# Moving a head's attention steps in a hand-planned stream of weights: the join with the cached keys, squares, maxima, exponentials and copies some steps later

## Chip, cores and metric

The kernel runs as one program on the 8 cores of one Trainium2 chip. The time is the device time in us of the slowest core, from one launch of all eight. No core talks to another: each owns 74 rows of the output and reads all weights itself, so that the slowest core is the time. Engines are named as the profile does: PE (TensorE), PEld (its weight loads), DVE (VectorE), ACT (ScalarE), POOL (GpSimd), SP (SyncE, which here issues nearly all transfers).

## The reference

One layer of a hybrid of attention and convolution, in float32, for 512 new frames of one stream and 64 frames of another, which has 1024 cached keys and values per head:

```python
h = _rmsnorm(x, norm_g) * (1 + scale[:, None]) + shift[:, None]      # scale, shift, gate from silu(c) @ w_ada
z = einsum('btd,de->bte', h, w_in)                                   # 2048 -> 11272
q, k, v, f_logit, g_a, glu_in, g_b, m_a, m_b = split(z)
q = _rmsnorm(q, q_g); k = _rmsnorm(k, k_g)                           # per head, 8 heads of 128
attn = softmax(q k^T * scale + F_q - F_k, causal) v                  # F: running sum of log_sigmoid(f_logit + b_f)
y_a = attn * silu(g_a)
u = ga_lin * sigmoid(ga_gate)                                        # from glu_in
y_b = silu(_layernorm(depthwise_causal_conv31(u))) * silu(g_b)
merged = sigmoid(m_a) * (y_a @ w_oa) + sigmoid(m_b) * (y_b @ w_ob)
x = x + gate[:, None] * (merged @ w_out)
```

It returns the two streams' x, their keys, values, log forgets and the last 30 inputs of the convolution.

## The kernel before

**Tiling.** A core holds a window of 512 frames, of which the last 74 are its own. Keys and values are worked out for the whole window, everything else for the own frames. Cached keys (`past_k`, 512 KB a head) and values (`past_v`, 576 KB a head) come by DMA, one head at a time into one buffer each. On the cores of the new stream they are zeros; the same instructions run everywhere.

**The stream of weights.** All weights come as a list `STREAM` of 338 pieces of up to 128 x 1024 floats (512 KB), through a ring of 12 slots (`RING`, tile `w_raw`, issued by SP in `load_piece`). The first 80 pieces (`FIRST`) are those of `w_ada` and head 0's keys and values. After them come chunks of the own frames' projections (q, the attention's gate ga, glu's gl and gg, gb, the merge gates ma and mb), the keys and values of heads 3 to 7 (`kv`, with heads 0 to 2 dealt with in the first part), and half pieces' worth of the gate's product (`gate`), mixed by `make_plan`. float32 is multiplied in three passes of a rounded high part and the rest: ACT makes `w_hi` (L724), DVE `w_lo` (L937), up to 8 pieces ahead of PE, and PE multiplies hi by hi, hi by lo and lo by hi: 6 matmuls of 512 columns for a chunk's piece (L1493), 24 for one of keys or values (L1474). The gate's pieces are not multiplied on PE; DVE adds them up (L950). `w_hi` has eight buffers, so a helper reaches its list of a step only about when PE is done with the step before.

**The plan.** What is not a piece of the stream is a stage, put at a step of the stream by `make_plan` (L96 to L315), which adds up PE's estimated time (`busy`) and finds the step with `follows(us, n)` (the first at which so many us of PE's work have passed since the start of step n) and `begins(us, n)` (the same from its end). Each engine has its own list; within a step PE first multiplies the piece and then does the step's stages. The lists are in-order, and stages wait for each other by semaphores.

For head t, with its lines: `k_square` (ACT squares k, L854, high part) and `k_square_low` (DVE, L1126, `sq_lo`); `k_sum` (PE, L1386 and L1387, sums of squares by a matmul with ones); `k_root` (ACT); `k_norm` (DVE, L1133); `k_join` (DVE, L1138 and L1139: waits for `past_k` and adds the cached keys that the window shares); `scores` (PE, L1393 to L1407); `past_k` of head t+1 (SP, L597, waits for the scores); `score_max` (DVE, L1143, L1144); `exp` (ACT, L870); `turn v` (PE, transposes of v, L1353) and `v_tok` (DVE, L1152, adds cached values, waits for `past_v`); `turn_probs` (PE, L1414); `values` (PE, L1426, waits for the `k_sum` and `attend` that used its bank); `past_v` of head t+1 (SP, L601); `attend` (DVE, L1167, `y_a`). `turn q`, `turn u` and `turn gb` (PE, L1358, tile `nat`) transpose the chunks; they share one PSUM bank with `turn v`, so each waits until the one before it has been read. `k_sum` and `values` share a bank (`B_AV`) too. POOL runs the 31 taps of the convolution (L694, L700), from some 283 us on.

Of the kernel before, what the change touches and what calls it, by code (L numbers as in the profile page):

```python
# [69 lines left out]
HC = CW // P  # L70
# [25 lines left out]
def make_plan():  # L96
# [49 lines left out]
    def at(engine, n, *stage):  # L146
        stages[engine].setdefault(n, []).append(stage)

    def pe(n, us, *stage):
        at("pe", n, *stage)  # L150
        busy[n] += us

    def ended(n):
        return sum(busy[:n + 1])

    def begins(us, n):

        m = n + 1
        while m < len(stream) - 1 and ended(m - 1) < ended(n) + us:
            m += 1  # L160
        return m

    def follows(us, n):

        m = n
        while m < len(stream) - 1 and ended(m) < ended(n - 1) + us:
            m += 1
        return m


    n = first + 1
    pe(n, 1, "turn", "f", 0)
    at("dve", n + 1, "forget_z")
    n = begins(0.5, n)
    at("act", n, "forget_exp")
    n = begins(4, n)
    at("dve", n, "forget_log")
    n = follows(6, n)
    pe(n, 2, "forget_sums")
    at("dve", n + 1, "bias")  # L180
    n = begins(1.5, n)
    at("act", n, "bias_high")
    n = begins(1, n)
    at("dve", n, "bias_low")
    bias = follows(4, n)
    at("sp", n + 2, "store_logf", 0)

    queries, gated = {}, {}
    for name, c in [u[1:3] for u in stream if u[0] == "chunk" and u[3] == 0]:
        n = where["chunk", name, c, PIECES - 1]  # L190
        if name == "q":
            at("act", n + 1, "q_square", c)
            n = begins(1, n)
            at("dve", n, "q_sums", c)
            n = begins(1, n)
            at("act", n, "q_root", c)
            at("dve", n, "q_norm", c)
            n = follows(10, n)
            pe(n, 0.3, "turn", "q", c)
            at("act", n + 1, "q_cols", c)  # L200
            queries[c] = follows(2.5, n + 1)
        if name == "ga":
            at("act", n + 1, "sigmoid", "ga", c)
            at("dve", begins(2.5, n), "attn_gate", c)
            gated[c] = begins(2.5, n)
        if name == "gg":
            at("act", n + 1, "sigmoid", "gg", c)
            at("dve", n + 1, "glu", c)
            n = follows(8.5, n + 1)
            pe(n, 0.3, "turn", "u", c)  # L210
            at("dve", n + 1, "conv_in", c)
            at("act", n + 2, "conv_tail", c)
            if c:
                at("sp", n + 3, "store_conv", c)
        if name == "gb":
            at("act", n + 1, "sigmoid", "gb", c)
            n = begins(2.5, n)
            at("dve", n, "conv_gate", c)
            n = follows(4, n)
            pe(n, 0.3, "turn", "gb", c)  # L220
            at("act", n + 1, "gate_cols", c)
        if name in ("ma", "mb"):
            at("act", n + 1, "merge_gate", name, c)

    start, squares, b, d = first + 1, first + 1, bias, first
# [3 lines left out]
    def keep(h, v, n):  # L229

        if h < H:
            if v or h >= later_keys:
                n = max(n, where["kv", h, v, KT // KV_K - 1])
            at("act", n + 1, "keep_kv", h, v)
            kept[h, v] = n + 2

    for t in range(H):
        n = max(squares, kept.get((t, 0), first))
        at("act", n, "k_square", t)
        at("dve", start, "select", t)  # L240
        n = begins(2.5 if t else 0.6, n - 1)
        at("dve", n, "k_square_low", t)
        n = follows(7 if t else 2.4, n)
        pe(n, 0.5, "k_sum", t)
        at("act", n + 1, "k_root", t)
        n = max(begins(3, n), start)
        at("dve", n, "k_norm", t)
        squares = n + 1
        keep(t + HEADS0, 0, n)
        n = begins(0.5, n)  # L250
        at("dve", n, "k_join", t)
        at("sp", n + 2, "store_k", t)
        at("sp", max(kept.get((t, 1), first), n), "store_v", t)
        b = max(follows(6 if t else 3, n), queries[t // HC], bias, follows(2, d + 1))
        pe(b, 2.3, "scores", t)
        at("sp", b + 1, "past_k", t + 1)
        at("dve", b + 1, "score_max", t)
        e = begins(2, b)
        at("act", e, "exp", t)
        n = max(begins(0, b) if t else first + 12, kept.get((t, 1), first), begins(5, d))  # L260
        for m in chunk_turns:
            if m <= n < follows(4.5, m):
                n = follows(4.5, m)
        pe(n, 0.5, "turn", "v", t)
        at("dve", n + 1, "v_tok", t)
        keep(t + HEADS0, 1, n + 1)
        n = max(follows(6, e), n + 1)
        pe(n, 0.6, "turn_probs", t)
        at("act", n + 1, "turned_probs", t)
        at("dve", n + 1, "probs_inverse", t)  # L270
        d = max(follows(8, n + 1), gated[t // HC])
        pe(d, 2.0, "values", t)
        at("sp", d + 1, "past_v", t + 1)
        at("dve", d + 1, "attend", t)
        start = b + 1

    n = max(follows(3, d + 1), where["chunk", "ma", 0, 0])
    pe(n, 0.5, "turn_attended")
    at("act", n + 1, "attended_high")
    at("dve", begins(1, n), "attended_low")  # L280
    n = where["chunk", "ma", 2, 1]
    at("dve", n, "channel_tiles", 0)
    n = follows(4, n)
    pe(n, 0.2, "channel_sum", 0)
    at("dve", n + 1, "centre")
    n = begins(2.5, n)
    at("act", n, "ln_square")
    n = begins(1.5, n)
    at("dve", n, "channel_tiles", 1)
    n = follows(4, n)  # L290
    pe(n, 0.2, "channel_sum", 1)
    at("act", n + 1, "ln_root")
    n = begins(2, n)
    at("dve", n, "ln_scale")
    n = begins(1, n)
    at("act", n, "ln_silu")
    n = begins(4, n)
    at("dve", n, "conv_branch")
    n = begins(0, n)
# [3 lines left out]
    for j in range(KT // HC):  # L303
        n = where[(("pb", 1, 1), ("pa", 2, 1), ("pb", 2, 1), ("pa", 3, 1))[j]]
        pe(n, 0.9, "gate_sum", j)
        at("act", n + 1, "gate_row", j)
        n = where["pb", j, H // CK - 1]
        at("dve", n + 1, "merge", j)
        n = follows(6, n + 1)
# [5 lines left out]


STREAM, PLAN = make_plan()
STEPS = len(STREAM) + 2
RAW_ONLY = ("ada", "gate")
# [1335 lines left out]
```

## Time and profile before

| | us |
|---|---|
| median of 3 timed runs (lowest, highest) | 633.09 (632.55, 633.29) |
| the profiled execution, its time | 636.94 |
| its span, slowest core (core 6) | 635.2 |
| spans of the cores 0 to 7 | 633.1, 629.8, 629.7, 631.2, 632.0, 629.4, 635.2, 628.3 |
| busy in the span: PE, PEld, DVE, ACT, POOL | 590.5, 398.2, 469.9, 368.0, 184.2 |
| DMA: packets, mean rate | 192.53 MB, 303 GB/s |

The profile is of one execution, which took 3.85 us more than the median. Starts and durations are us from the span's start. A matmul of 512 columns is shown with some 0.39 us, but a new one starts every 0.23 us: rates are read from starts. Three parts follow each other: up to about 162 us `w_ada` and the first keys and values, then the pieces 80 to 209 (the last is head 7's values, on core 6 done at 427.1 us), then the merge gates, the two output products and `w_out`.

### The profile page before, as it was taken

What the parts mean: (1) busy time and instruction counts of PE and PEld (TensorE: products, weight loads), DVE (VectorE), ACT (ScalarE), POOL (GpSimd) and SP (SyncE); (2) the same over time, 40 slices, a digit from 0 to 9 for tenths busy, and PEclk for the clock granted to TensorE, in tenths of its full rate; (3) what the DMA queues carried; (4) which work ended last, traced back from release to release, by engine and by line L of the source; (5) the groups of instructions that cost most, each with busy time, mean ns of one, the idle gap of its engine ahead of it and who ended that gap; (6) DMA issues with size and microseconds to landing.
All of it is one profiled execution on the core that took longest, in us unless ns stands there. A gap on an engine that the chain in (4) does not pass through costs nothing.

```text
span 635.2 us, 8514 instructions; the slowest of 8 cores (628.3 to 635.2 us)
## 1 busy us (share of the span) xinstructions
PE 590.5 (93%) x3142; PEld 398.2 (63%) x3142; DVE 469.9 (74%) x496; ACT 368.0 (58%) x467; POOL 184.2 (29%) x147
## 2 busy tenths in 40 slices
PE   5359999999999999989999999999999989899986
PEld 4135666667576777757777777776566656556553
DVE  2523333337688867779799986997999978989884
ACT  4423333337657646563754574864966996676762
POOL 2000000000000000089999806999970001100000
PEclk9679999999999999989999999999999989899999
DMA  8999999999999999998999999979999999999993
GB/s 216 316 335 317 328 334 322 329 332 326 322 309 304 227 336 300 308 276 269 281 300 304 322 292 275 333 256 240 327 318 327 338 317 326 309 332 325 338 334 125
DMA packets 56937, 192.53 MB, mean 303 GB/s; under 512 B 9966, under 2 KB 10350, under 8 KB 56383
## 3 DMA queue, kind: packets, MB, share of 16 engines
q1 hardware_dynamic: 56896, 191.99, 95.2%
q8 instruction: 25, 0.41, 0.3%
q14 instruction: 16, 0.13, 0.1%
HBM read 190.62 MB, written 1.34 MB: 302 GB/s over the span
## 4 chain that ended last, share of the span: by engine, by line
PE 58%; DMA 27%; DVE 5%; SPq 4%; ACT 3%; issue 2%; ACTq 0%; DVEq 0%
PE ps L1493 23%; DMA w_raw<-in_w 22%; PE ps L1474 13%; PE ps L1300 5%; DMA past_k<-in_past_k 5%; PE ps L1510 5%; DVE w_lo L937 4%; PE ps L1426 3%; PE ps L1407 2%; PE ps L1524 2%; SPq L628 2%; ACT w_hi L724 2%; PE ps L1271 1%; SPq L577 1%; ACT L715 1%
## 5 line engine op out<-in xcount | busy, mean ns | idle before, releaser
L937 DVE TENSOR_TENSOR w_lo<-w_raw,w_hi 128x1024 fp32r<-128x1024 f32 (+1 forms) x240 | 317.7, 1355 | 73.3 <-ACT w_hi L724 71.8
L724 ACT ACTIVATE w_hi<-w_raw 128x1024 fp32r<-128x1024 f32 (+1 forms) x240 | 245.6, 1048 | 139.3 <-DMA w_raw<-in_w 92.4
L694 POOL TENSOR_TENSOR taps<-ext,conv_w 128x296 f32<-128x296 f32 x62 | 78.4, 1267 | 292.9 <-DVE ext L1108 288.4
L1493 PE MATMUL ps<-w_hi,h_hi 128*74 128x512 f32 (+1 forms) x288 | 117.1, 406 | 3.1 <-DVE w_lo L937 3.0
L1493 PE MATMUL ps<-w_lo,h_hi 128*74 128x512 f32 (+1 forms) x288 | 114.1, 396 | 0.0
L1493 PE MATMUL ps<-w_hi,h_lo 128*74 128x512 f32 (+1 forms) x288 | 113.9, 395 | 0.0
L700 POOL TENSOR_TENSOR acc<-taps,acc 128x296 f32<-128x296 f32 x58 | 94.1, 1623 | 0.0
L1493 PEld LDWEIGHTS ps<-w_hi,h_hi 128*74 128x74 f32 (+1 forms) x288 | 43.3, 150 | 28.5 <-DVE w_lo L937 7.7
L1493 PEld LDWEIGHTS ps<-w_lo,h_hi 128*74 128x74 f32 (+1 forms) x288 | 43.3, 150 | 24.1 <-issue 1.1
L1474 PE MATMUL ps<-h_hi,w_hi 128*128 128x512 f32 x144 | 56.7, 394 | 0.0
L1493 PEld LDWEIGHTS ps<-w_hi,h_lo 128*74 128x74 f32 (+1 forms) x288 | 43.5, 151 | 20.4 <-issue 0.7
L1474 PE MATMUL ps<-h_hi,w_lo 128*128 128x512 f32 x144 | 56.2, 390 | 0.0
L1474 PE MATMUL ps<-h_lo,w_hi 128*128 128x512 f32 x144 | 56.1, 390 | 0.0
L1300 PE MATMUL ps<-h_hi,w_hi 128*128 128x512 f32 x112 | 46.0, 411 | 0.0
L950 DVE SCALAR_TENSOR_TENSOR gate_acc<-w_raw,c_silu,gate_acc 128x1024 f32<-128x1024 f32 x30 | 44.6, 1488 | 0.0
L1271 PE MATMUL ps<-w_raw,c_pad 128*32 128x256 f32 x512 | 36.1, 406 | 8.7 <-DMA w_raw<-in_w 8.6
L1300 PE MATMUL ps<-h_hi,w_lo 128*128 128x512 f32 x112 | 43.9, 392 | 0.0
L1300 PE MATMUL ps<-h_lo,w_hi 128*128 128x512 f32 x112 | 43.8, 391 | 0.0
L979 DVE TENSOR_TENSOR h_lo<-x_t,h_hi 128x512 fp32r<-128x512 f32 x16 | 11.0, 689 | 35.1 <-PE ps L1310 32.7
L762 ACT ACTIVATE x_t<-x_t,shift_s,scale_c 128x448 f32<-128x448 f32 x16 | 12.1, 755 | 39.5 <-DVE scale_c L1001 39.5
L1271 PEld LDWEIGHTS ps<-w_raw,c_pad 128*32 128x32 f32 x512 | 15.1, 116 | 28.8 <-DMA w_raw<-in_w 16.5
L1474 PEld LDWEIGHTS ps<-h_hi,w_hi 128*128 128x128 f32 x144 | 27.1, 188 | 5.8
(196 smaller groups left out, 745.3 us busy)
## 6 DMA issues: line engine op xcount, KB each, us to landing
w_raw<-in_w SPq DMA_DIRECT2D x322, 512.0 KB, 10.2
w_raw<-in_w_kv SPq DMA_DIRECT2D x16, 448.0 KB, 12.3
past_v<-in_past_v SPq DMA_DIRECT2D x8, 576.0 KB, 7.3
x_t<-in_x SPq DMA_DIRECT2D x4, 1024.0 KB, 12.4
past_k<-in_past_k SPq DMA_DIRECT2D x8, 512.0 KB, 10.2
x_own<-in_x_own SPq DMA_DIRECT2D x4, 128.0 KB
out_y<-y_out SPq DMA_DIRECT2D x4, 128.0 KB
ext<-in_state SPq DMA_DIRECT2D x1, 416.0 KB, 10.9
```

Of the source, the lines that this page charges most:

```text
L628: sp.dma_start(dst[:], a[name]).then_inc(const_in, 16)
L694: pool.tensor_tensor(taps[:, w % 2], ext[:, four, w:w + OWN], conv_w[:, four, w:w + 1].broadcast_to([P, HC, OWN]), ALU.mult).then_inc(conv ...
L700: pool.tensor_tensor(acc[:] if w < W else cv[:, four], taps[:, (w - 1) % 2], acc[:] if w > 1 else conv_w[:, four, W:W + 1].broadcast_to([P ...
L724: act.activation(w_hi[:, s % PARTS, 0:w], w_raw[:, n % RING, 0:w], ACT.Copy).then_inc(hi_ready, 1)
L937: dve.tensor_tensor(w_lo[:, n % RING, 0:w], w_raw[:, n % RING, 0:w], w_hi[:, s % PARTS, 0:w].bitcast(F32), ALU.subtract).then_inc(lo_ready, 1)
L950: ins = dve.scalar_tensor_tensor(out=dst, in0=w_raw[:, n % RING], scalar=c_silu[:, k:k + 1], in1=dst, op0=ALU.mult, op1=ALU.add)
L1271: mm = pe.matmul(ps[TC * j:TC * (j + 1), B_SS, 0:2 * P], c_pad[:, CK * q + kk], w_raw[:, n % RING, 2 * P * j:2 * P * (j + 1)], start=(q == ...
L1300: mm = pe.matmul(ps[:, j], w[:, P * j:P * (j + 1)], x[:, k], start=(k == 0 and m == 0), stop=(k == KT - 1 and m == 2))
L1426: mm = pe.matmul(ps[0:OWN, B_AV, 0:P], p_t[0:n, j], v_tok[:, j] if j < ST else past_v[0:n, j - ST], start=(j == 0), stop=(j == KEY_T - 1))
L1474: mm = pe.matmul(ps[:, B_KV], w[:, P * kk:P * (kk + 1)], x[:, k], start=(k == 0 and m == 0), stop=(k == KT - 1 and m == 2))
L1493: mm = pe.matmul(ps[0:WIN - first, chunk_bank(name, c)], x[:, k, first:WIN], w[:, CW * kk:CW * (kk + 1)], start=(k == 0 and m == 0), stop= ...
L1510: mm = pe.matmul(ps[0:OWN, 2 * (j % 2) + b], x[:, k], w[:, CW * kk:CW * (kk + 1)], start=(k == 0 and m == 0), stop=(k == H - 1 and m == 2))
```

## The change

Only `make_plan` is changed, so that the same instructions stand in another order.

```diff
@@ q
             at("dve", n, "q_sums", c)
+            n = begins(3, n)
+            at("act", n, "q_root", c)
             n = begins(1, n)
-            at("act", n, "q_root", c)
             at("dve", n, "q_norm", c)
-            n = follows(10, n)
+            n = follows(8, n)
             pe(n, 0.3, "turn", "q", c)
@@ u
-            at("act", n + 2, "conv_tail", c)
+            at("act", n + 5, "conv_tail", c)
@@ for t in range(H)
         n = max(begins(3, n), start)
         at("dve", n, "k_norm", t)
-        squares = n + 1
+        squares = n + 3
         keep(t + HEADS0, 0, n)
-        n = begins(0.5, n)
+        n = max(begins(0.5, n), start + 7 if t else 0)
         at("dve", n, "k_join", t)
         at("sp", n + 2, "store_k", t)
         at("sp", max(kept.get((t, 1), first), n), "store_v", t)
-        b = max(follows(6 if t else 3, n), queries[t // HC], bias, follows(2, d + 1))
+        b = max(follows(6 if t else 3, n), queries[t // HC], bias, follows(4, p + 1) if t else 0)
         pe(b, 2.3, "scores", t)
         at("sp", b + 1, "past_k", t + 1)
-        at("dve", b + 1, "score_max", t)
-        e = begins(2, b)
+        at("dve", b + 2, "score_max", t)
+        e = begins(3, b)
         at("act", e, "exp", t)
...
         pe(n, 0.6, "turn_probs", t)
+        p = n
...
-    at("act", n + 1, "attended_high")
-    at("dve", begins(1, n), "attended_low")
+    at("act", n + 3, "attended_high")
+    at("dve", begins(1, n + 2), "attended_low")
```

The scores of a head were held until the values of the head before were multiplied (`follows(2, d + 1)`); now they follow its transposed probabilities (`p`), so that scores(t+1) stand before values(t). `start` is the step behind the scores of the head before. The steps that come out, before and after:

| stage | heads 0 to 7 before | after |
|---|---|---|
| scores (PE) | 101, 117, 131, 145, 159, 173, 187, 215 | 105, 120, 133, 148, 162, 176, 189, 214 |
| values (PE) | 115, 129, 143, 157, 171, 185, 199, 229 | 122, 136, 150, 164, 178, 192, 204, 229 |
| turn v (PE) | 92, 120, 136, 148, 162, 176, 192, 216 | 92, 128, 142, 156, 170, 184, 198, 215 |
| k_join (DVE), heads 1 to 7 | 104, 120, 134, 148, 162, 183, 211 | 113, 128, 141, 156, 170, 185, 210 |
| past_k (SP), heads 1 to 7 | 102, 118, 132, 146, 160, 174, 188 | 106, 121, 134, 149, 163, 177, 190 |
| past_v (SP), heads 1 to 7 | 116, 130, 144, 158, 172, 186, 200 | 123, 137, 151, 165, 179, 193, 205 |
| k_sum (PE), heads 4 to 7 | 137, 152, 178, 205 | 143, 157, 178, 204 |

turn q(1) goes from step 152 to 157 and turn q(0) from 96 to 102; `v_tok(3)` from 149 to 157; `score_max(3)` from 146 to 150 and `exp(3)` from 149 to 151; `attend(4)` from 172 to 179; `conv_tail(0)` from 135 to 138; `attended_high` from 233 to 235 and `attended_low` from 234 to 236. From line 210 on the changed kernel's lines are two higher (L937 is L939, L1386 is L1388, and so on).

**DVE, the third head's turn to the fourth.** `kn<-kn,past_k` is `k_join(3)`, `sq_lo` the squares of head 4, `y_a` `attend(1)`, `stat_max` `score_max(2)`, `v_tok` that of head 2. Before:

```order
L1143 TENSOR_REDUCE stat_max<-ps 74x1
L1144 TENSOR_SCALAR stat_neg<-stat_max 74x1
L1122 TENSOR_SCALAR sel<-ones,sel_col 128x74
L1133 SCALAR_TENSOR_TENSOR kn<-kv_raw,qk_g,sq 128x512
L937 TENSOR_TENSOR w_lo<-w_raw,w_hi 128x1024 x2
L1108 TENSOR_TENSOR ext<-ext,ps 128x416
L1139 TENSOR_TENSOR kn<-kn,past_k 128x448
L1126 TENSOR_TENSOR sq_lo<-sq,sq_hi 128x512
L937 TENSOR_TENSOR w_lo<-w_raw,w_hi 128x1024
```

Now:

```order
L1169 SCALAR_TENSOR_TENSOR y_a<-ps,stat_inv,y_a 74x128
L939 TENSOR_TENSOR w_lo<-w_raw,w_hi 128x1024
L952 SCALAR_TENSOR_TENSOR gate_acc<-w_raw,c_silu,gate_acc 128x1024
L1128 TENSOR_TENSOR sq_lo<-sq,sq_hi 128x512
L939 TENSOR_TENSOR w_lo<-w_raw,w_hi 128x1024 x2
L1141 TENSOR_TENSOR kn<-kn,past_k 128x448
L939 TENSOR_TENSOR w_lo<-w_raw,w_hi 128x1024
L952 SCALAR_TENSOR_TENSOR gate_acc<-w_raw,c_silu,gate_acc 128x1024
L1154 TENSOR_TENSOR v_tok<-ps,past_v 128x512
```

The squares' low part stood right behind the join and now stands ahead of it; the maxima (`stat_max`) no longer stand close before it, and `v_tok` follows three rows behind the join.

**PE, the turn of q(1).** `nat` are the transposes of q(1), `probs` those of head 3's probabilities, `sq_hi` and `sq_lo` k_sum(5). Before:

```order
L1414 MATMUL ps<-ident,probs 64x74
L1493 MATMUL ps<-w_hi,h_hi 74x512
L1493 MATMUL ps<-w_hi,h_lo 74x512
L1493 MATMUL ps<-w_lo,h_hi 74x512
...
L1358 MATMUL ps<-ident,nat 128x74 x4
L1386 MATMUL ps<-sq_hi,ones_r 128x512
L1387 MATMUL ps<-sq_lo,ones_r 128x512
```

Now:

```order
L1476 MATMUL ps<-h_hi,w_hi 128x512
L1476 MATMUL ps<-h_lo,w_hi 128x512
L1476 MATMUL ps<-h_hi,w_lo 128x512
L1360 MATMUL ps<-ident,nat 128x74 x4
L1416 MATMUL ps<-ident,probs 128x74 x8
L1416 MATMUL ps<-ident,probs 64x74
L1388 MATMUL ps<-sq_hi,ones_r 128x512
L1389 MATMUL ps<-sq_lo,ones_r 128x512
```

A piece of values (L1476, 24 matmuls, the end of it is shown) stands directly ahead of the transposes, where two chunk pieces and the probabilities' transposes stood.

**PE, values(4).** Before, followed by a chunk's piece:

```order
L1474 MATMUL ps<-h_hi,w_lo 128x512
L1426 MATMUL ps<-v_tok,p_t 74x128 x4
L1426 MATMUL ps<-past_v,p_t 74x128 x5
L1493 MATMUL ps<-w_hi,h_hi 104x512
L1493 MATMUL ps<-w_hi,h_lo 104x512
L1493 MATMUL ps<-w_lo,h_hi 104x512
```

Now:

```order
L1428 MATMUL ps<-v_tok,p_t 74x128 x4
L1428 MATMUL ps<-past_v,p_t 74x128 x5
L1388 MATMUL ps<-sq_hi,ones_r 128x512
L1389 MATMUL ps<-sq_lo,ones_r 128x512
L1495 MATMUL ps<-w_hi,h_hi 104x512
```

k_sum(6) (L1388, L1389), which stood behind another piece, stands between the values and the next piece. At values(6) and k_sum(7) it is the same.

## Rows read from the trace of the kernel before

**Rows 1.** Windows of core 6: us, busy us (instructions) per engine, clock, DMA share, GB/s.
```profile
162.20:427.10 264.90, 260.91 (x1273) 190.95 (x1270) 222.12 (x216) 160.13 (x208) 129.84 (x92) 0.99 0.96 297
427.10:625.00 197.90, 189.10 (x830) 114.99 (x830) 176.76 (x158) 143.83 (x162) 50.02 (x34) 0.98 0.98 316
425.00:430.00 5.00, 5.00 (x24) 3.60 (x23) 4.79 (x5) 2.16 (x3) 4.84 (x4) 1.00 0.25 82
```

**Rows 2.** Cores: span and mean granted clock of cores 4 and 6.
```profile
core 4: 632.0 us, clock 0.981
...
core 6: 635.2 us, clock 0.979
```

**Rows 3.** Waits on cores 4 and 6, 200 to 427 us: total us, times, longest.
```profile
PEld ps L1386 <- DVE sq_lo L1126: 2.0, 2, 1.1
...
PEld ps L1386 <- DVE sq_lo L1126: 3.4, 3, 2.5
```

**Rows 4.** Chain of waits of core 6, 259 to 284 us: start, us, what.
```profile
263.86 10.94 DMA past_k<-in_past_k
...
275.93 1.30 DVE sq_lo L1126
```

**Rows 5.** PE timelines of core 6 (three rows), core 0, core 4: start, us, [idle before].
```profile
277.28 0.50 PE L1386 MATMUL ps<-sq_hi,ones_r 128*128 128x512 f32 x1 [2.36 <-DVE sq_lo L1126]
...
277.90 0.63 PE L1493 MATMUL ps<-w_hi,h_hi 128*74 128x512 f32 x1
...
281.26 0.39 PE L1493 MATMUL ps<-w_lo,h_hi 128*74 128x512 f32 x1
...
276.68 0.50 PE L1386 MATMUL ps<-sq_hi,ones_r 128*128 128x512 f32 x1 [1.56 <-DVE sq_lo L1126]
...
278.02 0.50 PE L1386 MATMUL ps<-sq_hi,ones_r 128*128 128x512 f32 x1 [0.95 <-DVE sq_lo L1126]
```

**Rows 6.** DVE timeline of core 2 (the last row from a shorter window).
```profile
270.80 0.98 DVE L1139 TENSOR_TENSOR kn<-kn,past_k 128x448 f32<-128x448 f32 x1 [2.33 <-DMA past_k<-in_past_k]
...
272.94 1.70 DVE L937 TENSOR_TENSOR w_lo<-w_raw,w_hi 128x1024 fp32r<-128x1024 f32 x1
...
277.97 0.68 DVE L1152 TENSOR_TENSOR v_tok<-ps,past_v 128x512 f32<-128x512 f32 x1
...
290.53 0.33 DVE L1167 SCALAR_TENSOR_TENSOR y_a<-ps,stat_inv,y_a 74x128 f32<-74x128 f32 x1
...
315.56 1.70 DVE L950 SCALAR_TENSOR_TENSOR gate_acc<-w_raw,c_silu,gate_acc 128x1024 f32<-128x1024 f32 x1
```

**Rows 7.** PE timeline of core 2.
```profile
270.61 0.60 PE L1353 MATMUL ps<-ident,kv_raw 128*128 128x128 f32 x4
...
300.79 0.74 PE L1414 MATMUL ps<-ident,probs 74*128 74x74 f32 x9
301.33 0.44 PE L1493 MATMUL ps<-w_hi,h_hi 128*74 128x512 f32 x1
...
302.76 0.42 PE L1358 MATMUL ps<-ident,nat 74*128 74x74 f32 x4
...
303.52 0.40 PE L1493 MATMUL ps<-w_hi,h_hi 128*74 128x512 f32 x1
...
306.30 0.40 PE L1474 MATMUL ps<-h_hi,w_hi 128*128 128x512 f32 x1
...
311.77 1.03 PE L1426 MATMUL ps<-v_tok,p_t 128*74 128x128 f32 x8
```

**Rows 8.** Lines of DVE on core 2, 225 to 268 us, then 275 to 360 us.
```profile
L937 DVE TENSOR_TENSOR w_lo<-w_raw,w_hi 128x1024 fp32r<-128x1024 f32 x15 | 18.2, 1221 | 7.9 <-ACT w_hi L724 7.9
...
L937 DVE TENSOR_TENSOR w_lo<-w_raw,w_hi 128x1024 fp32r<-128x1024 f32 x32 | 50.9, 1616 | 1.1 <-ACT w_hi L724 1.1
```

**Rows 9.** Costliest groups, core 6: the product on POOL.
```profile
L694 POOL TENSOR_TENSOR taps<-ext,conv_w 128x296 f32<-128x296 f32 x62 | 78.4, 1267 | 292.9 <-DVE ext L1108 288.4
```

**Rows 10.** Tile past_v, core 6: its transfers.
```profile
DMA to landing us min/median/max: 6.9/7.3/11.2
```

## The prediction

> **What bounds the kernel now.** I read busy time by stretch first, then the spans of the cores, then PE's waits, then the chain through the longest one.
>
> From 427.1 us on, core 6 moves 316 GB/s with its DMA engines busy for 98% [rows 1]. The DMA engines rest at 425 to 430 us (share 0.25, all slots of the weights' ring are full or their transfers not yet released), when PE ends the last piece of head 7's values; from there each landing sets the pace, and neither the bytes nor their order change. So this last part is as long after the change as before it, and all that counts is when PE ends that piece. Up to there PE sets the pace: it is busy for 260.9 of 264.9 us, and every idle us of PE moves the end by as much.
>
> The cores differ just there: core 6 takes 635.2 us, core 4 632.0 us [rows 2]. PE of core 6 waits 3.4 us in three places for `sq_lo`, core 4 2.0 us in two [rows 3]. The chain of core 6 shows why [rows 4]: `past_k` of head 3 is issued at 263.86 us, behind the weights in the queue, and lands 10.94 us later; `k_join(3)` waits for it on DVE, and `sq_lo` of head 4, next in DVE's list, is done at 277.23 us, which k_sum(4) on PE waits for. Of that gap of 2.36 us a second cost follows [rows 5]: the eight matmul pitches from 277.90 to 281.26 us take 3.36 us, where at the usual 0.23 us they take 1.84. The granted clock is at 1.2 GHz there, after 2.36 us without work. A gap of 1.56 us on core 0 brought the same, one of 0.95 us on core 4 did not. So core 6 has lost 3.4 + 1.5 = 4.9 us.
>
> **What the change takes away.** `k_join(t)` stands seven steps behind the issue of `past_k(t)` and no longer two, and the squares' low part stands ahead of it. In these seven steps PE does one piece of keys or values (306.30 to 311.77, 5.47 us) and four chunk pieces (six pitches of 0.23 us each, 1.38 us), 11.0 us and the transposes, against the landing's 10.94 us [rows 7, 4]. What is left of a late landing holds DVE only and no longer a `sq_lo`. So the waits for `sq_lo` go: core 6 comes to 635.2 - 4.9 = 630.3 us, core 4 to 630.0 us. The slowest is then at **630.3 us**. This is the largest gain that I see; the least is what core 4 loses, 2.0 us.
>
> **What it adds, first place: turn q(1).** In step 157 PE now turns v(3), multiplies one piece of values and then turns q(1), which must wait until DVE's `v_tok(3)` has read the same PSUM bank. It had the same wait before, with one piece more, two chunk pieces and the scores' transposes in between. DVE is full here. Take core 2, which had no stall:
> - DVE: from `k_join(3)` at 270.80 us to the end of the gate product at 315.56 + 1.70 = 317.26 us are 46.5 us, with one wait of 1.1 us [rows 6, 8]. Before `attend(1)`, at which DVE now waits for PE, it has by the new list already done the two lows and the gate product from 272.94 to 277.97 us: minus 5.0. `attend(1)` itself comes in: plus 0.3. All else up to `v_tok(3)` is the same. The wait of 1.1 us was one for a w_hi behind the squares, which now stand three steps later: minus 1.1; the new place of the exponentials ahead of a w_hi gives some of it back, estimated at 0.3, and the hand-over from PE at 0.2. That is 41.2 us from the end of values(1) to the end of `v_tok(3)`.
> - PE: from 270.61 us (end of the keys' piece) to 311.77 us are 41.2 us [rows 7]. Of these the transposes of the probabilities (300.79 to 301.33, 0.5 us) and turn q with k_sum (302.76 to 303.52, 0.8 us) now come behind. PE is ready after 39.9 us.
>
> So PE waits 41.2 - 39.9 = **1.3 us**. The bounds: 0 (the w_lo run at 1.22 us each and not at 1.62 [rows 8], which would give DVE 5 us back), and 2.4 us (the wait of 1.1 us stays). The clock: 1.3 us lie between the 0.95 us that cost nothing and the 1.56 us that cost 1.5 [rows 5]; it is nearer to the latter, and since every core gets this wait it is enough that one of the later ones pays: **1.5 us** (0 to 1.6).
>
> DVE's speed next to GpSimd is one place to weigh a rule. The rows say: 1.22 us for a w_lo before the convolution, 1.62 us while it runs [rows 8]. The Trainium skill (SBUF — State Buffer, Who interferes with whom) says that a VectorE instruction with both inputs in SBUF contends with a GpSimd one that reads SBUF, and that the loser blocks for the whole instruction. As a mechanism of this kernel (rival 5): a product on POOL takes 1.27 us [rows 9], and each of 14 w_lo before `v_tok(3)` would lose all of it instead of the 0.4 us that I count; 12 us more. That the mean rises by 0.4 us speaks against it.
>
> **Second place: k_sum(6) and k_sum(7).** values(4) and k_sum(6) now stand in one step (178), values(6) and k_sum(7) in another (204), on the same PSUM bank, so PE must wait in between for `attend`, one step later in DVE's list. If DVE is on time, that is a 0.33 us instruction [rows 6], 0.05 us back to PE (277.23 to 277.28 [rows 4, 5]), and an estimated 0.2 us until the product has left the pipeline: 0.6 us each, **1.2 us** in all, bounds 0.4 and 2.0. I take DVE to be on time, since the wait at turn q(1) gives it 1.3 to 2.8 us.
>
> **What costs nothing.** values(t) now comes behind scores(t+1), so past_v(t+1) is issued some 7 steps later, right behind values(t). It lands after 7.3 us at the median, 11.2 at most [rows 10]. Between `attend(2)` and `v_tok(3)` DVE's list has four w_lo of 1.62 us [rows 8], two gate products of 1.70, `sq_lo` of 1.30 and the join of 0.98 [rows 6, 4], 12.2 us: hidden. Before the convolution they are shorter (four w_lo of 1.22 us alone save 1.6) and a landing near the maximum shows. A late one costs DVE what it is late (rival 3). The last past_v goes from step 200 to 205 and so into the DMA engines' idle time at 425 to 430 us [rows 1]; without that cover its 0.6 MB would cost 1.9 us at 316 GB/s. The stores of k and v follow `k_join` on SP's queue as before and wait for nothing else. q_root, q_norm and turn q(0), scores(0) and all of head 0 move by 3 to 7 steps, with head 7's steps fixed by its weights, so nothing is queued behind them at the end. ScalarE loads as many tables as before. `attended_high` and `attended_low` come two steps later in the part bound by landings, and their users some 40 pieces after: nothing.
>
> [...] The rows' 7 to 11 us stand behind the weights in the queue and are what counts.
>
> **Sum**, on the profiled execution: 635.2 - 4.9 + 1.3 + 1.5 + 1.2 = 634.3 us, 0.9 us less. That execution took 636.94 us, 3.85 us over the median of 633.09 us. I move the median by the same: **632.2 us**. About 0.2% (1.3 us) is what a measurement of this kernel can tell from no change.
>
> **Rivals.** Each time is the span less 635.2 plus 633.09, rounded.
> 1. DVE keeps up: the stall at turn q(1) stays under 0.95 us, say 0.5 us, and the clock at 2.4 GHz. For it: the wait for w_hi may vanish and `v_tok` and the like are short; against: DVE busy but for 1.1 us from 270.80 us on. 630.3 + 0.5 + 1.2 = 632.0, so 629.9 us. Chance 0.30.
> 2. No new wait at all shows: 630.3, so 628.2 us. Against it is the list itself, which puts k_sum(6) right behind values(4). 0.08.
> 3. Slower: the wait for past_k becomes one for past_v. If `v_tok(2)` to `v_tok(4)` each hold DVE by 2 us, it comes 6 us later to `attend(4)`, on which k_sum(6) waits. It decides from the 3 us on that I take PE's three heads to leave DVE. Price: 3 us at k_sum(6) and 1.5 us of clock on top of the forecast: 638.8, so 636.7 us. For it: landings of up to 11.2 us; against: the median of 7.3. 0.14.
> 4. Slower: in the timed executions, 3.85 us shorter, past_k lands sooner and the slowest core has only core 4's 2.0 us to lose. Then the gain is 2.0 and the new waits cost 4.0: 635.1 us. 0.10.
> 5. Slower: each w_lo blocks for a whole product of POOL, as worked out above: 12 us on top, 644 us. 0.02.
> The forecast has 0.36, and of its own spread (630.9 to 634.5) two thirds lie within 0.2%.
>
> **Numbers.** Faster by over 0.2%: 0.29 of rival 1, 0.08, and 0.06 of the forecast, 0.43. Within: 0.24 of the forecast, 0.01 of rival 1 and 0.03 of rival 4, 0.28. Slower: 0.14 and 0.02 of rivals 3 and 5, 0.07 of rival 4 and 0.06 of the forecast, 0.29. The range 629.2 to 636.9 leaves out rival 2, rival 5 and the far ends of 1 and 3.
>
> **What would show it.** No idle time of DVE before the join of `kn` with `past_k` in heads 3 to 5, or no `sq_lo` behind it; PE idle before the transposes of `nat` of q(1), ended by `v_tok`, near 1.3 us on all eight cores, and matmuls of 0.63 us behind it; PE idle of 0.4 to 0.6 us before two of the `sq_hi` matmuls, ended by `y_a`; the last part, from the end of head 7's values to the end, as long as before; the cores within 3 us of each other. Wrong it is if DVE idles before `v_tok` in the convolution's time, if k_sum(6) waits over 1 us, or if the last part changes its length.

## The result: slower by 1.7%

The changed kernel takes 643.11 us (median of 4 runs, 642.52 to 644.11), the kernel before in the same session 632.82 us (630.77 to 633.29): a ratio of 1.0171, with a 95% interval of 1.0144 to 1.0197. Forecast were 632.2 us and a range up to 636.9. The prediction was wrong in sign and in size. (In the sessions of the experiments some executions were disturbed; all ratios below compare the undisturbed ones, so that a ratio and not a median is given.)

**Cores.** The profiled execution of the changed kernel took 644.11 us. Spans and mean granted clocks, to be held against [rows 2]:

```profile
core 0: 637.7 us, clock 0.978
core 1: 633.4 us, clock 0.981
core 2: 642.4 us, clock 0.972
core 3: 631.8 us, clock 0.980
core 4: 632.1 us, clock 0.977
core 5: 640.3 us, clock 0.972
core 6: 637.6 us, clock 0.977
core 7: 633.7 us, clock 0.978
```

Core 2, which had no stall before and 629.7 us, is the slowest now; core 6 comes to 637.6 from 635.2 us. No core is under the 630.3 us at which I expected the slowest without new waits.

**Where the time went.** The waits of PE and DVE on core 2 between 280 and 370 us (total, times, longest):

```profile
DVE w_lo L939 <- ACT w_hi L726: 12.7, 6, 4.7
...
PE ps L1360 <- DVE v_tok L1154: 4.8, 1, 4.8
...
PE ps L1388 <- DVE y_a L1169: 3.5, 1, 3.5
```

`sq_lo` is no longer among them, which stood in [rows 3]. Two others have come, at just the two places of the forecast, turn q(1) and k_sum(6). PE's timeline of core 2 around both and at k_sum(7) (start, us, in brackets the idle time before):

```profile
317.54 0.76 PE L1360 MATMUL ps<-ident,nat 74*128 74x74 f32 x4 [4.83 <-DVE v_tok L1154]
...
320.15 0.63 PE L1495 MATMUL ps<-w_hi,h_hi 128*104 128x512 f32 x1
...
322.71 0.40 PE L1495 MATMUL ps<-w_hi,h_hi 128*104 128x512 f32 x1
```
```profile
368.49 0.77 PE L1388 MATMUL ps<-sq_hi,ones_r 128*128 128x512 f32 x1 [3.49 <-DVE y_a L1169]
...
374.06 0.40 PE L1495 MATMUL ps<-w_lo,h_hi 128*104 128x512 f32 x1
```
```profile
425.71 0.47 PE L1388 MATMUL ps<-sq_hi,ones_r 128*128 128x512 f32 x1 [0.53 <-DVE y_a L1169]
```

Turn q(1) waits 4.83 us, k_sum(6) 3.49 us, k_sum(7) 0.53 us: 8.85 us. Behind the first two the clock is at 1.2 GHz: matmuls of 0.63 us stand where 0.39 us is usual, up to 322.71 and 374.06 us. From 317.54 to 322.71 us are 5.17 us for work that takes 2.78 at 2.4 GHz (1.40 from turn q(1) to the first piece, as core 7 shows in the last section, and six pitches of 0.23), so 2.4 us are lost; behind k_sum(6), 5.57 us stand for 3.08 (k_sum 0.55 and eleven pitches of 0.23), another 2.5 us. Together 13.7 us, on a core whose span grew by 12.7. In the window row of core 2 around the first wait the granted clock is 0.81 in the mean, and the DMA engines, to which PE gives no slots back, are busy for 58% only (columns as in [rows 1]):

```profile
312.00:330.00 18.00, 13.17 (x57) 9.08 (x56) 13.31 (x12) 8.47 (x13) 17.44 (x16) 0.81 0.58 185
```
Over all cores turn q(1) waits 2.8 to 5.9 us, k_sum(6) 0.53 to 3.49, k_sum(7) 0.53 on every one.

**Why DVE was late there.** The first chain of waits of core 2 that leads to turn q(1), and the one that leads to k_sum(6):

```profile
288.35 8.52 DMA w_raw<-in_w
...
296.89 1.07 ACT w_hi L726
...
297.98 0.04 DVE w_lo L939
...
315.18 1.70 DVE gate_acc L952
316.88 0.61 DVE v_tok L1154
...
317.54 0.76 PE ps L1360 x4
```
```profile
352.13 9.90 DMA w_raw<-in_w
...
362.06 1.07 ACT w_hi L726
...
368.08 0.27 DVE y_a L1169
...
368.49 0.77 PE ps L1388
```

A slot of the ring is given back, the next weights take 8.52 us to land, ACT makes `w_hi`, and from 297.98 us on DVE works without a break of over 0.3 us through its list up to `v_tok(3)`, done at 317.49 us. PE had been ready at 312.71. This transfer held DVE up by 0.12 us only: DVE has had no longer break than 0.24 us since 285.98, so up to turn q(1) it was full.

At k_sum(6) a transfer of 9.90 us stands at the head of the chain, and `y_a` of `attend(4)` at its end, but on this core DVE was not full. Between the two places it stood in five waits for `w_hi`, 11.2 us in all, while in the kernel before it is busy for 45.93 of the 46 us from 318 to 364. The first and longest of the five I put down to PE's own stand, which gave no slots back: from 320 to 324 us the DMA engines move nothing (DVE's row, then the window row).

```profile
323.99 1.71 DVE L939 TENSOR_TENSOR w_lo<-w_raw,w_hi 128x1024 fp32r<-128x1024 f32 x1 [4.69 <-ACT w_hi L726]
```
```profile
320.00:324.00 4.00, 4.00 (x13) 2.73 (x13) 0.01 (x1) 3.94 (x8) 3.81 (x6) 0.66 0.00 0
```

`attend(4)` stands in DVE's in-order list behind the `w_lo` whose weights came late, and starts 3.0 us after values(4) ended. In DVE's own timeline of core 2 up to turn q(1) the two things stand that my sum had left out:

```profile
262.32 1.23 DVE L939 TENSOR_TENSOR w_lo<-w_raw,w_hi 128x1024 fp32r<-128x1024 f32 x1 [2.63 <-ACT w_hi L726]
...
275.31 0.34 DVE L1169 SCALAR_TENSOR_TENSOR y_a<-ps,stat_inv,y_a 74x128 f32<-74x128 f32 x1
...
285.98 1.80 DVE L939 TENSOR_TENSOR w_lo<-w_raw,w_hi 128x1024 fp32r<-128x1024 f32 x1 [1.52 <-ACT w_hi L726]
...
306.14 1.71 DVE L952 SCALAR_TENSOR_TENSOR gate_acc<-w_raw,c_silu,gate_acc 128x1024 f32<-128x1024 f32 x1
307.77 3.47 DVE L939 TENSOR_TENSOR w_lo<-w_raw,w_hi 128x1024 fp32r<-128x1024 f32 x2
311.16 1.32 DVE L1128 TENSOR_TENSOR sq_lo<-sq,sq_hi 128x512 fp32r<-128x512 f32 x1
312.41 1.10 DVE L1141 TENSOR_TENSOR kn<-kn,past_k 128x448 f32<-128x448 f32 x1
313.43 1.82 DVE L939 TENSOR_TENSOR w_lo<-w_raw,w_hi 128x1024 fp32r<-128x1024 f32 x1
315.18 1.70 DVE L952 SCALAR_TENSOR_TENSOR gate_acc<-w_raw,c_silu,gate_acc 128x1024 f32<-128x1024 f32 x1
316.81 0.68 DVE L1154 TENSOR_TENSOR v_tok<-ps,past_v 128x512 f32<-128x512 f32 x1
```

DVE gets to `attend(1)` at 275.31 us, 2.4 us after PE has finished values(1) at 272.94, since it had waited 2.63 us for a `w_hi` before; and it waits another 1.52 us at 285.98. From 272.94 to 317.49 us are 44.6 us, where I had 41.2. PE's side, 39.8 us, was forecast as 39.9. The rows from 306.14 us on are what DVE has to do after turn v(3) ends at 307.25 (306.65 and 0.60): 10.2 us without a wait. In the kernel before, `sq_lo` stands behind `v_tok(3)`, and nothing stands between the join and `v_tok(3)`; there it is 6.2 us of work and one wait of 1.1 us.

**What the trace of before had to say.** These rows of the kernel before, PE then DVE of core 2, were not read for this:

```profile
293.52 0.60 PE L1353 MATMUL ps<-ident,kv_raw 128*128 128x128 f32 x4
```
```profile
312.64 1.40 PE L1426 MATMUL ps<-past_v,p_t 128*74 128x128 f32 x10
```
```profile
300.74 0.68 DVE L1152 TENSOR_TENSOR v_tok<-ps,past_v 128x512 f32<-128x512 f32 x1
```
```profile
319.56 0.33 DVE L1167 SCALAR_TENSOR_TENSOR y_a<-ps,stat_inv,y_a 74x128 f32<-74x128 f32 x1
```

`v_tok(3)` ends at 301.42 us, 7.3 us behind the end of the transposes that it reads (294.12). `attend(3)` starts 5.5 us after values(3) ended. DVE already was that late; there was merely nothing on PE behind it that asked for the result so soon: turn q(1) began 8.9 us behind turn v(3) (from 293.88, when the transposes have left PE, to 302.76 [rows 7]), and the next k_sum stood pieces away. The change took the distance at turn q(1) to 5.7 us (307.00 to 312.71 us) and that at k_sum(6) to nothing.

### The profile page after: what moved, and what is told of

Read it like the earlier page. It is cut to its first block, busy times and chain, and to the rows that moved or that the text cites. A ratio compares the mean times of both kernels' runs of the same rounds, so it can differ in the third digit from the quotient of the medians.

```text
span 642.4 us, 8514 instructions; the slowest of 8 cores (631.8 to 642.4 us)
## 1 busy us (share of the span) xinstructions
PE 591.3 (92%) x3142; PEld 399.8 (62%) x3142; DVE 464.2 (72%) x496; ACT 367.4 (57%) x467; POOL 171.0 (27%) x147
## 4 chain that ended last, share of the span: by engine, by line
PE 61%; DMA 19%; DVE 7%; SPq 5%; ACT 4%; issue 4%; ACTq 0%; DVEq 0%
PE ps L1495 23%; DMA w_raw<-in_w 19%; PE ps L1476 13%; PE ps L1302 5%; PE ps L1512 4%; PE ps L1526 4%; DVE w_lo L939 4%; ACT w_hi L726 2%; PE ps L1273 2%; SPq L579 2%; PE ps L1428 2%; SPq L630 2%; PE ps L1409 2%; DVE gate_acc L952 1%; PE ps L1416 1%
## 5 line engine op out<-in xcount | busy, mean ns | idle before, releaser
L939 DVE TENSOR_TENSOR w_lo<-w_raw,w_hi 128x1024 fp32r<-128x1024 f32 (+1 forms) x240 | 309.3, 1321 | 93.5 <-ACT w_hi L726 92.2
L696 POOL TENSOR_TENSOR taps<-ext,conv_w 128x296 f32<-128x296 f32 x62 | 74.8, 1208 | 303.7 <-DVE ext L1110 299.2
L702 POOL TENSOR_TENSOR acc<-taps,acc 128x296 f32<-128x296 f32 x58 | 84.6, 1459 | 0.0
L1476 PE MATMUL ps<-h_hi,w_hi 128*128 128x512 f32 x144 | 57.2, 397 | 0.0
L1476 PE MATMUL ps<-h_hi,w_lo 128*128 128x512 f32 x144 | 56.2, 390 | 0.0
L1476 PE MATMUL ps<-h_lo,w_hi 128*128 128x512 f32 x144 | 56.0, 389 | 0.0
L1476 PEld LDWEIGHTS ps<-h_hi,w_lo 128*128 128x128 f32 x144 | 27.0, 188 | 5.8
## 6 DMA issues: line engine op xcount, KB each, us to landing
ext<-in_state SPq DMA_DIRECT2D x1, 416.0 KB, 11.3
```

Of the source, the lines that this page charges most:

```text
L696: pool.tensor_tensor(taps[:, w % 2], ext[:, four, w:w + OWN], conv_w[:, four, w:w + 1].broadcast_to([P, HC, OWN]), ALU.mult).then_inc(conv ...
L702: pool.tensor_tensor(acc[:] if w < W else cv[:, four], taps[:, (w - 1) % 2], acc[:] if w > 1 else conv_w[:, four, W:W + 1].broadcast_to([P ...
L939: dve.tensor_tensor(w_lo[:, n % RING, 0:w], w_raw[:, n % RING, 0:w], w_hi[:, s % PARTS, 0:w].bitcast(F32), ALU.subtract).then_inc(lo_ready, 1)
L1476: mm = pe.matmul(ps[:, B_KV], w[:, P * kk:P * (kk + 1)], x[:, k], start=(k == 0 and m == 0), stop=(k == KT - 1 and m == 2))
```

## The experiments

Ratios are to the kernel before, run in the same session, in five rounds. The changed kernel itself was not run again in these sessions, so a difference of some tenths of a per cent from its 1.0171 is not by itself an effect of an edit; what the edits did is read from the waits.

### The join alone

```diff
# on the kernel before
-        n = begins(0.5, n)
+        n = max(begins(0.5, n), start + 7 if t else 0)
         at("dve", n, "k_join", t)
```

> The kernel before, with k_join(t) alone set seven steps behind the scores of the head before (heads 1 to 5: steps 109, 125, 139, 153, 167 instead of 104, 120, 134, 148, 162). Main theory: this part of the change does what I said of it; no DVE idle before the join, no wait for sq_lo on PE after 200 us, the slowest core at 630 us, time 628 to 630.5 us, 0.4 to 0.7% below the kernel before. Rival theory: the executions that are timed lose nothing there, or scores(4), six us of PE behind the join, wait for it: 632 us or more.

Measured: ratio 0.9972 (0.9955 to 0.9990). On no core does PE wait for `sq_lo` after 200 us, nor DVE for `past_k`; the spans are 628.1 to 630.7 us. The whole of DVE's waits for a transfer is gone from core 6, where [rows 4] had 10.94 us of landing in the chain. The first part of the prediction holds in kind but not in size: 0.28%, where 0.4 to 0.7 was expected. It fits that the profiled execution of before was 3.85 us over its median and so had more to lose than the timed ones. This version is faster than the kernel before and, by the two ratios, than the changed one.

### Turn q(1) two steps later

```diff
# on the changed kernel
-            n = follows(8, n)
+            n = follows(12 if c else 8, n)
             pe(n, 0.3, "turn", "q", c)
```

> The changed kernel with the transposes of q(1) two steps later on PE (159 instead of 157), nothing else. Main theory: PE's 2.8 to 5.9 us before turn q(1) are one wait for v_tok(3), for which DVE's list (eight pieces ahead of PE) simply takes longer than PE's; the 2.6 to 3.5 us before k_sum(6) on three cores are its echo, because the standing PE gives no slots back and the next weights come late. Then both go: no gap before turn q(1) over 0.5 us, 0.53 us at k_sum(6) on all eight cores, slowest core 4.8 + 3.0 + some 4 us of slow clock shorter, about 631 us. Rival theory: k_sum(6)'s wait has its own cause, attend(4) standing late in DVE's list: then it stays at 2.6 us or more on some cores and the time is 635 to 637 us. A third: DVE is so late that the wait moves along to the next place, turn v(4) or k_sum(5): 640 us or more.

Measured: ratio 1.0115 (1.0068 to 1.0162). PE's waits on core 1:

```profile
313.71 0.50 PE L1388 MATMUL ps<-sq_hi,ones_r 128*128 128x512 f32 x1 [1.19 <-DVE sq_lo L1128]
...
318.74 0.47 PE L1360 MATMUL ps<-ident,nat 74*128 74x74 f32 x4 [1.52 <-DVE v_tok L1154]
```
```profile
364.86 0.77 PE L1388 MATMUL ps<-sq_hi,ones_r 128*128 128x512 f32 x1 [4.93 <-DVE y_a L1169]
```

Four of eight cores have no wait of over 0.6 us left around turn q(1), one has 0.69, and cores 1, 5 and 7 still have 1.52 there and 1.0 to 1.9 before k_sum(5). But k_sum(6) now waits 3.2 to 4.9 us on every core, where five had 0.53 to 1.42. My main theory, that the second wait is only an echo of the first, fell: k_sum(6) waits longer without it. I read it as the reverse: while PE stands at turn q(1), DVE catches up, and this had made k_sum(6) cheap on five cores. This is not the whole of it, as the standing PE also holds the weights back: in the changed kernel DVE stands for 4.4 to 4.7 us for a `w_hi` soon behind turn q(1) on all eight cores.

### k_sum(6) and k_sum(7) one step later

```diff
# on the changed kernel
-        n = follows(7 if t else 2.4, n)
+        n = follows(7 if t else 2.4, n) + (1 if t in (6, 7) else 0)
         pe(n, 0.5, "k_sum", t)
```

> The changed kernel with k_sum(6) and k_sum(7) one step later (179 and 205), apart from values(4) and values(6); what follows from it in the plan: scores(6) at 192 instead of 189, scores(7) at 215 instead of 214, values(7) at 230. Main theory: turn q(1) still costs 2.8 to 5.9 us and its clock; the waits of 0.53 us before k_sum go on all cores, and the 2.6 to 3.5 us on cores 2, 5 and 7 shrink to about 1 us or less with their 2.6 us of slow clock. The slowest is then core 6 or 0 as they are, 637.7 less 1: about 637 to 638 us. Rival theory, that k_sum's place is the larger part: below 634 us.

Measured: ratio 1.0120 (1.0086 to 1.0154). The 0.53 us before k_sum(7) are gone everywhere. k_sum(6) waits 1.3 to 1.7 us on five cores and not at all on three; a chunk's piece of 1.4 us in between took that much of it. Turn q(1) costs 4.0 to 6.2 us. The slowest core has 640.5 us, more than the 637 to 638 expected, as the wait at turn q(1) was longer in this execution: 5.5 us in the mean of the cores, where the changed kernel has 4.1, although the order of the instructions is the same up to there. So one execution differs from another by over 1 us at this place.

### The convolution held back

```diff
# on the changed kernel, GpSimd
             for c in range(H // HC):
                 pool.wait_ge(u_ready, c + 1)
                 four = slice(HC * c, HC * (c + 1))
+                if c == 0:
+                    pool.wait_ge(w_used, multiplied(158))
```

> The changed kernel, with GpSimd's convolution of the first half held until PE has multiplied piece 158, that is until the transposes of q(1) are over; the same work, about 45 us later. It tells whether DVE's slowness beside GpSimd makes the wait. If it does (14 w_lo at 1.22 and not at 1.62 us, three gate products at 1.27 and not 1.70 us are 7 us less on DVE): no gap or one under 0.5 us before turn q(1). If DVE is late because its weights come late: a gap of 2 us or more stays. The time is not the same question, as the convolution may now end too late for the convolution branch: 632 us if it does not, up to 660 us if it does.

Measured: ratio 1.0207 (1.0172 to 1.0242). The group of `w_lo` on core 2 between 275 and 312 us, of the changed kernel and of this run (count, total, mean ns, idle before and its releaser):

```profile
L939 DVE TENSOR_TENSOR w_lo<-w_raw,w_hi 128x1024 fp32r<-128x1024 f32 x14 | 20.9, 1506 | 1.6 <-ACT w_hi L726 1.5
```
```profile
L941 DVE TENSOR_TENSOR w_lo<-w_raw,w_hi 128x1024 fp32r<-128x1024 f32 x13 | 15.8, 1221 | 7.8 <-ACT w_hi L728 7.6
```

Without GpSimd beside it a `w_lo` takes 1.22 us and with it 1.51 (in the same view `sq_lo` takes 0.68 and 1.32 us), and still 2.6 to 4.5 us of the wait at turn q(1) stay (3.19 on core 2, where it was 4.83). What DVE gained in speed it stood idle for `w_hi`: 7.6 us and not 1.5. So two limits lie close together, DVE's work beside GpSimd and the arrival of weights; taking one away leaves the other. The time is no measure of it: with the convolution now beside what follows, k_sum(6) waits 1.9 to 5.3 us on the eight cores, and the kernel is slower than the changed one. The Trainium skill (SBUF — State Buffer, Who interferes with whom) has the loser of such a contention blocked for the whole instruction. The rows show a rise of 0.3 us in the mean, so the 12 us of rival 5 did not come, and it was not this that made the forecast wrong.

### The helpers one piece less ahead

```diff
# on the changed kernel
-LANDED = RING - 4
+LANDED = RING - 5
```

> The changed kernel with the helpers' lists of halves running 7 pieces ahead of PE and not 8 (LANDED = RING - 5), every stage where it was. Theory now: a stage in a helper's list of step n+1 is reached only behind the w_lo of piece n+8, which has left HBM only after PE gave back the slot of piece n-4; so the waits at turn q(1) and k_sum(6) are the time from such a slot through DMA, ACT and DVE, less PE's work on four pieces. One piece fewer ahead takes one w_lo off at turn q(1), 4.8 less 1.8 = 3 us on core 2 and about 1 to 4 us elsewhere, and at k_sum(6) w_lo(186) and what is behind it, so that 3.5 us go to 0.5 to 1 us. The slowest core 636 to 639 us. Rival: DVE is simply overloaded from 260 us on; then the number of pieces ahead changes nothing in the sum of the two waits (6 to 8 us on the slowest core) or the weights come late for PE itself, which would show as waits of L1495 or L1476 for w_lo.

Measured: ratio 1.0126 (1.0103 to 1.0150). Turn q(1) waits 1.7 to 5.8 us (mean of the cores 3.5, where it was 4.1), k_sum(6) 0.53 to 3.6 (mean 1.2, was 1.7); PE waits for no `w_lo`. The slowest core has 638.0 us, within what I expected, but cores differ by more than the effect of one piece. Core 2 came to 1.67 us at turn q(1), less than the 3 us expected, but four cores stayed above the 4 us expected elsewhere, and k_sum(6) stayed above 1 us on four. One `w_lo` more or less ahead of the stage is not the main thing; how much it is this run doesn't settle, since executions with the same lists had means of 4.1, 5.5 and 5.1 us at turn q(1) (the changed kernel, the run with k_sum moved and the next one).

### attend(4) and attend(6) a step earlier, then v_tok(3) too

```diff
# on the changed kernel; the second line in the second run only
-        at("dve", d + 1, "attend", t)
+        at("dve", d + (t not in (4, 6)), "attend", t)
-        at("dve", n + 1, "v_tok", t)
+        at("dve", n + (-1 if t == 3 else 1), "v_tok", t)
```

> The changed kernel with attend(4) and attend(6) one step earlier in DVE's list (178 and 204), ahead of score_max and of w_lo(186). Theory: k_sum(6)'s wait is w_lo(186) 1.2 us and the maxima 1.4 us shorter, so 3.5 to 1.1 us on core 2, at the floor of 0.53 us where it was under 3; turn q(1) is as it was, 2.8 to 6 us. Slowest core about 638 us. Rival, DVE overloaded by the sum of its work: nothing is gained at k_sum(6) but what is lost behind it, total unchanged at 642 us.

Measured: ratio 1.0132 (1.0107 to 1.0157). k_sum(6) is at the floor of 0.53 us on six cores, 0.62 and 1.23 on the others; turn q(1) waits 3.1 to 6.9 us, the slowest core 640.0 us. The 2.6 us that stood ahead of `attend(4)` in the list were what k_sum(6) waited for, as expected.

> As e8, and v_tok(3) two steps earlier in DVE's list (155 instead of 157), ahead of two w_lo, a gate product and the join, 6.3 us of DVE's work. Theory: the wait at turn q(1) goes to under 0.5 us on all cores, k_sum(6) keeps 0.5 to 1.5 us; but the 5 us that PE no longer stands at turn q(1) are 5 us that DVE and the weights no longer get before k_sum(6), as in the run with turn q(1) moved, where k_sum(6) then waited 3.2 to 4.9 us; less the 2.6 us of e8 that is 0.6 to 2.3 us. Slowest core 632 to 635 us. Rival, an echo: k_sum(6) at the floor and 631 us.

Measured: ratio 1.0060 (1.0040 to 1.0080), the slowest core 635.0 us. Turn q(1) waits on one core only (1.68 us), and k_sum(6) waits again, 1.0 to 3.0 us, in spite of its earlier `attend`. The theory had under 0.5 us at turn q(1) on all cores, 0.6 to 2.3 us at k_sum(6) and 632 to 635 us: right in kind, too low for one core at turn q(1) and for two at k_sum(6). `v_tok(3)` passed 6.3 us of DVE's work, and a wait of 3.1 to 6.9 us was gone on seven cores. So `v_tok`'s place in DVE's list makes the wait at turn q(1), and k_sum(6) waits without it.

### Everything apart

```diff
# on the changed kernel
-            n = follows(8, n)
+            n = follows(13 if c else 8, n)
             pe(n, 0.3, "turn", "q", c)
-        n = follows(7 if t else 2.4, n)
+        n = follows(7 if t else 2.4, n) + {5: 1, 6: 4, 7: 1}.get(t, 0)
         pe(n, 0.5, "k_sum", t)
```

> The changed kernel with every PE stage that waited for DVE moved away from what it waits for: turn q(1) at 161 instead of 157, k_sum(5) at 158 instead of 157, k_sum(6) at 182 instead of 178, k_sum(7) at 205 instead of 204 (scores(4), (5), (6) come 2 to 3 steps later by the plan). DVE's work is the same and as late as before. Theory, lag of DVE against distance on PE: v_tok(3) is 8 to 11 us behind turn v(3) and PE now has a piece of values and three chunk pieces in between, 9.6 us, so at most 1.5 us is left at turn q(1); attend(4) is up to 5 us behind values(4), with 4 to 6 us of PE in between, so under 1 us is left. The slowest core 630 to 632 us, the time 0 to 0.4% below the kernel before. Rival, DVE as the bound by the sum of its work: new waits of 3 us or more at the next places (scores, turn v, values) and 0.8% or more above the kernel before.

Measured: ratio 0.9996 (0.9981 to 1.0011): the whole loss of 1.7% is gone. The largest waits that are left are 1.19 us before turn q(1), on core 6, and 0.81 us before k_sum(6), on core 1. Core 5 has both kinds:

```profile
317.94 0.48 PE L1360 MATMUL ps<-ident,nat 74*128 74x74 f32 x4 [1.07 <-DVE v_tok L1154]
```
```profile
362.62 0.47 PE L1388 MATMUL ps<-sq_hi,ones_r 128*128 128x512 f32 x1 [0.67 <-DVE y_a L1169]
```

`v_tok(3)` is 8.7 to 11.8 us behind turn v(3), as late as in the changed kernel or later; only PE no longer asks for it. So DVE was late, but it was not the bound: its sum of work fits. The 0.28% that the join alone gave do not show here; what takes them is not known.

### The price tested on the kernel before

```diff
# on the kernel before
             n = follows(10, n)
-            pe(n, 0.3, "turn", "q", c)
+            pe(n - 2 * c, 0.3, "turn", "q", c)
```

> The kernel before with turn q(1) at step 150 instead of 152 (k_sum(5) with it, 151 instead of 152), all else as it was. It tests the price by the rows of before: v_tok(3) ends 7.2 to 7.4 us behind turn v(3) on six cores, 7.8 on core 4 and 8.8 on core 6, and PE now has only the piece of keys or values of step 150 in between, 5.4 us. Theory: a gap of about 1.9 us before turn q(1) on the quiet cores (7.3 less 5.4), 2.4 to 3.4 on the late ones, and 1.2 to 1.5 us of slow clock behind it; time 0.3 to 0.6% above the kernel before. Rival, the hand-over price that I used at k_sum (0.6 us at most): below 0.15%.

Measured: ratio 1.0052 (1.0035 to 1.0069). PE's wait before turn q(1), core 1 and core 7:

```profile
305.54 0.48 PE L1358 MATMUL ps<-ident,nat 74*128 74x74 f32 x4 [1.91 <-DVE v_tok L1152]
```
```profile
302.52 0.48 PE L1358 MATMUL ps<-ident,nat 74*128 74x74 f32 x4 [2.48 <-DVE v_tok L1152]
```

The gap is 1.69 to 2.48 us on the eight cores, where lag less distance had given 1.9 for most. Moving one stage of 0.3 us by two steps costs 0.5%, and the rows of before give its price.

## Why the prediction was wrong

- **What bounds the kernel: right in the main.** From the start of the last matmul of head 7's values to the end the eight cores take 203.3 to 206.9 us in the changed kernel and 205.5 to 209.0 before. That is 1.5 us less in the mean and not "as long as before"; why is open. All the loss lies where PE sets the pace.
- **What the change takes away: right in kind, too large in size, and in part misread.** The 3.4 and 2.0 us of [rows 3] are idle time of PEld, the weight loads, which overlap PE's matmuls. PE's own waits in the same view are shorter (core 4, then core 6):

```profile
PE ps L1386 <- DVE sq_lo L1126: 1.3, 2, 0.9
```
```profile
PE ps L1386 <- DVE sq_lo L1126: 2.5, 2, 2.4
```

Core 6 thus had 2.5 + 1.5 = 4.0 us to lose and not 4.9; with this alone the forecast would have come to 633.1 us, no gain at all. No wait for `sq_lo` is left behind 200 us in the changed kernel either. Alone this part gives 0.28%, about 1.8 us.
- **Turn q(1), the step that failed first.** The place and PE's 39.9 us were right, DVE's 41.2 us were not: 44.6 on core 2. I had taken off a wait for `w_hi` of 1.1 us as belonging to the squares, and 1.5 us of it came back; and I had let DVE reach `attend(1)` together with PE, and it came 2.4 us later. The term of 1.3 us (bound 2.4) measured 2.8 to 5.9. The simple reading, `v_tok` 7.3 us late in before less 5.5 us of PE's piece, would have given 1.9, nearer but still too low, as the lag itself grew to 8.2 to 11.3 us with the new order of DVE's list.
- **k_sum(6): the step that failed outright.** "I take DVE to be on time" was contradicted by the rows of before, where `attend(3)` and `attend(4)` came 5.5 and 4.5 us behind their values. The hand-over price of 0.6 us held for k_sum(7) (0.53 on every core) and failed for k_sum(6) (up to 3.49).
- **The wait at turn q(1) gives DVE time: half of it.** The run with turn q(1) moved shows the gain, as k_sum(6) went up to 3.2 to 4.9 us. But the wait was 2.8 to 5.9 us, more than the 1.3 to 2.8 that I credited, and `attend(4)` was still late on six cores. Left out was what the standing PE does to the weights: DVE stood for 4.4 to 4.7 us for a `w_hi` behind it.
- **The clock: mis-sized.** I counted one fall of 1.5 us; core 2 had two, of 2.4 and 2.5 us.
- **Rivals.** Rivals 1 and 2 fell with the waits, and rival 5 with the `w_lo` of 1.51 us. Rival 3 had the right place and nearly the right price, 3 us at k_sum(6) and a second fall of the clock, but not the cause: on no core does DVE wait for `past_v` in this part. Its 636.7 us with up to 3.5 us more at turn q(1) would have been 640.2, against 643.1. Rival 4 was right about the smaller gain.
- **What stays open.** The lag of `v_tok(3)` is 7.2 to 8.8 us in one plan and 8.2 to 11.3 in the other. On core 2 the rows give the difference as instructions that now stand ahead of `v_tok(3)`, and the run that moved it ahead agrees. How much the convolution (mean wait 3.4 us at turn q(1) without it, 4.1 to 5.5 with it) and the eight pieces ahead have in it is not settled. How the wait at k_sum(6) divides between DVE's work and weights that are still under way was argued from the chains and not isolated.

## What to carry to other kernels

Where lists are planned by hand, read for each stage of a helper how long after its input it ends, in the trace, and hold that lag against the distance on the bound engine between the producer and whoever waits for the result. A helper that is late costs nothing until a stage is moved into its shadow; then the lag less the distance is paid, and the clock on top. A move that looks like a bare reordering should be priced at the lag and not at the hand-over. The lag must be that of the new list: here it grew by 1 to 3 us on every core, on core 2 because other instructions now stood ahead of the stage.

## What the hardware did that I had not expected

The length of a gap does not alone decide whether PE's clock falls. On core 7 of the changed kernel PE stood for 2.78 us and went on at 2.4 GHz, as the pitch of 0.23 us shows:

```profile
311.40 0.48 PE L1360 MATMUL ps<-ident,nat 74*128 74x74 f32 x4 [2.78 <-DVE v_tok L1154]
...
312.80 0.39 PE L1495 MATMUL ps<-w_hi,h_hi 128*104 128x512 f32 x1
313.03 0.40 PE L1495 MATMUL ps<-w_hi,h_lo 128*104 128x512 f32 x1
```

A gap of 3.06 us in the run with `attend` moved did the same, and so did the three of 1.52 and 1.53 us in the run with turn q(1) moved, while 1.56 us had been enough on core 0 before [rows 5]. Over both kernels and the nine experiments, on all cores between 200 and 427 us, all 41 gaps of more than 3.2 us were followed by slow matmuls, and 27 of the 47 between 1.4 and 3.2 us. What follows is 3 to 13 slow matmuls, which cost some 0.2 us each, 0.6 to 2.6 us. So two gaps, 0.95 and 1.56 us, were too few to say where the clock falls, as I had done for the wait at turn q(1).
